# Opening the first sequence with products of two weight pairs, its tokens in another order

### What does this kernel compute?

```python
def encoder_forward(x, norm_mix, w_in, ...):
    h = rmsnorm(x, norm_mix)
    z = h @ w_in
    a = pool_mixer(z[..., :POOL_WIDTH], ...) @ w_up_pool
    b = attention_branch(z[..., POOL_WIDTH:]) @ w_up_attn
    gates = sigmoid(h @ w_gate + b_gate)
    x = x + (g_a * a + g_b * b) @ w_out
    h = rmsnorm(x, norm_ffn)
    x = x + (silu(h @ w_ffn_gate) * (h @ w_ffn_up)) @ w_ffn_down
    return rmsnorm(x, norm_final)
```

### Which lines change?

In the first sequence only:

- the four low token tiles and the norm's gain are loaded first, then weight pair 0, then the four high tiles; each tile has a semaphore and, in this sequence, buffers that don't overlap (the first sequence has its own places for the tiles, the sums and the gain);
- the 28 parts are made kind by kind: A11 and A12 of all four token pairs, then S2 and A22, then S1, S3, S4;
- the products of pairs 0 and 1 are taken in the order 0, 2, 7, 9, 1, 3, 4, 5, 6, 8, 10, 11, 12, 13, with the first nine placed between the transposes; A11 and A12 of pair 1 (products 7 and 9) go to bank 6;
- the four sums of the last token pair are made by VectorE and not by GpSimd;
- TensorE waits for the identity alone and not for all four constants.

```diff
-ALL_BANKS = 21
+OPENING = (0, 2, 7, 9, 1, 3, 4, 5, 6, 8, 10, 11, 12, 13)
+PLACE = {m: k for k, m in enumerate(OPENING)}
+IN_FRONT = 9
+FIRST_PARTS = ([(part, p) for p in range(4) for part in ("A11", "A12")]
+               + [("S2", 0), ("A22", 0), ("A22", 1), ("S2", 1), ("A22", 2), ("A22", 3), ("S2", 3), ("S2", 2)]
+               + [("S1", p) for p in range(4)] + [(part, p) for part in ("S3", "S4") for p in (0, 1, 3, 2)])
+FIRST_BANKS = (0, 1, 6, 2, 3, 4, 5, 7, 1, 2, 3, 4, 5, 7, 1, 2, 3, 4, 5, 7, 2, 3, 4, 5, 4, 5, 7, 4)
...
+        def bank_of(s, n, b):
+            return 6 if s == 0 and n == 1 and b == 0 else bank0(n) + b
...
             def first_tokens(s):
 
-                load_tokens(s, 0)
-                sp.dma_start(gain1[:, :], norm_mix.partition_broadcast(P)).then_inc(gmix_in, 16)
-                load_tokens(s, 1)
+                halves = range(2) if s else (0,)
+                load_tokens(s, 0, halves)
                 if s == 0:
+                    load_tokens(s, 1, halves)
+                sp.dma_start(gain1[s][:, :], norm_mix.partition_broadcast(P)).then_inc(gmix_in, 16)
+                if s:
+                    load_tokens(s, 1)
+                load_tokens(s, 2, halves)
+                if s == 0:
+                    load_tokens(s, 3, halves)
                     load_pair(s, 0)
-                load_tokens(s, 2)
+                    for p in range(4):
+                        load_tokens(s, p, (1,))
...
         @block.gpsimd
...
                 if s == 0:
-                    mix_first(s, 0)
-                    mix_last(s, 0)
-                    mix_first(s, 1)
-                    mix_last(s, 1)
+                    (t1, t2), (b11, b12, b21, b22) = t_of(s, 0), quarters_of(s, 0)
+                    next11, _, next21, _ = quarters_of(s, 1)
                     first_pair_sum(s, 0)
-                    leading_lows(s, 0, (0,))
-                    mix_first(s, 2)
-                    mix_last(s, 2)
+                    low_part(s, 0, b11)
                     second_pair_sum(s, 0)
                     third_pair_sum(s, 0)
-                    mix_first(s, 3)
-                    mix_last(s, 3)
-                    leading_lows(s, 0, (1, 2, 3))
+                    low_part(s, 2, b21)
+                    mix_first(s, 0)
+                    low_part(s, 7, next11)
+                    mix_first(s, 1)
+                    low_part(s, 9, next21)
+                    mix_first(s, 2)
+                    low_part(s, 1, t2[:, :, :])
+                    for p in range(3):
+                        mix_s3(s, p)
+                    pool.wait_ge(t_made, due("t_made", s, 3))
+                    low_part(s, 3, b12)
+                    fourth_pair_sum(s, 0)
+                    low_part(s, 4, t1[:, :, :])
+                    low_part(s, 5, b21)
+                    for p in range(3):
+                        mix_s4(s, p)
+                    low_part(s, 6, b22)
...
         @block.tensor
         def _(pe):
-            pe.wait_ge(const_in, 16 * 4)
+            pe.wait_ge(ident_in, 16)
...
             def front_products(s):
 
                 if s == 0:
-                    part_transposes(s, range(21, 25))
+                    part_transposes(s, range(8))
                     leading_product(s, 0, 0)
-                    part_transposes(s, range(25, 28))
                     leading_rest(s, 0, 0)
+                    pair_product(s, 2)
+                    pair_product(s, 7)
+                    part_transposes(s, range(8, 11))
+                    pair_product(s, 9)
+                    part_transposes(s, range(11, 16))
                     pair_product(s, 1)
-                    pair_product(s, 2)
+                    part_transposes(s, range(16, 24))
                     pair_product(s, 3)
+                    pair_product(s, 4)
+                    pair_product(s, 5)
+                    part_transposes(s, range(24, 28))
+                    pair_product(s, 6)
...
             for s in range(SEQS):
                 if s == 0:
-                    first_stats(s, 0)
-                    first_stats(s, 1)
-                    part_his(s, range(7))
-                    first_stats(s, 2)
+                    for p in range(4):
+                        first_stats(s, p, (0,))
+                    part_his(s, range(4))
                     operand_hi(s, 0)
-                    part_his(s, range(7, 14))
-                    first_stats(s, 3)
-                    part_his(s, range(14, 18))
+                    first_stats(s, 0, (1,))
+                    part_his(s, range(4, 6))
+                    operand_hi(s, 2)
+                    part_his(s, range(6, 8))
+                    first_stats(s, 1, (1,))
+                    first_product(s, 0)
+                    first_stats(s, 2, (1,))
+                    first_stats(s, 3, (1,))
+                    operand_hi(s, 7)
+                    operand_hi(s, 9)
                     operand_hi(s, 1)
-                    part_his(s, range(18, 24))
-                    operand_hi(s, 2)
+                    first_product(s, 1)
+                    part_his(s, range(8, 11))
                     operand_hi(s, 3)
+                    part_his(s, range(11, 16))
+                    operand_hi(s, 4)
+                    part_his(s, range(16, 24))
+                    operand_hi(s, 5)
+                    operand_hi(s, 6)
                     part_his(s, range(24, 28))
...
                 if s == 0:
-                    for t in range(4):
-                        first_norm(s, t)
-                    part_los(s, range(7))
-                    for t in (4, 5):
-                        first_norm(s, t)
-                    part_los(s, range(7, 14))
-                    for t in (6, 7):
-                        first_norm(s, t)
-                    part_los(s, range(14, 28))
-                dve.wait_ge(const_in, 16 * 4)
+                    for p in range(4):
+                        first_norm(s, 2 * p)
+                    part_los(s, range(6))
+                    first_norm(s, 1)
+                    part_los(s, range(6, 8))
+                    for p in range(1, 4):
+                        first_norm(s, 2 * p + 1)
+                    last_pair_first()
+                    part_los(s, range(8, 11))
+                    last_pair_third()
+                    part_los(s, range(11, 14))
+                    last_pair_fourth()
+                    part_los(s, range(14, 20))
+                    after_product(s, 1)
+                    part_los(s, range(20, 24))
+                    after_product(s, 3)
+                    after_product(s, 4)
+                    part_los(s, range(24, 28))
+                dve.wait_ge(const_in, 16 * 3)
```

More of the change, by code:

```diff
@@ L161, with place, placed, mix_count @@
     HI2.setdefault(_key, []).append(_n + 1)
-ALL_BANKS = 21
+OPENING = (0, 2, 7, 9, 1, 3, 4, 5, 6, 8, 10, 11, 12, 13)
[5 more added lines that the diff above has]
+FIRST_BANKS = (0, 1, 6, 2, 3, 4, 5, 7, 1, 2, 3, 4, 5, 7, 1, 2, 3, 4, 5, 7, 2, 3, 4, 5, 4, 5, 7, 4)
+PARTS_AT = (FIRST_PARTS, [(part, p) for p in range(4) for part in TR_ORDER])
+PART_AT = [{key: f for f, key in enumerate(parts)} for parts in PARTS_AT]
+TILES_AT = [{key: n for n, key in enumerate(keys)} for keys in ([(p, e) for e in range(2) for p in range(4)],
+                                                              [(p, e) for p in range(4) for e in range(2)])]
+def place(s, m):
+    return m if s or m >= len(OPENING) else PLACE[m]
+def placed(s, k):
+    return k if s or k >= len(OPENING) else OPENING[k]
+def mix_count(s, part, p):
+    c = ("S1", "S2", "S3", "S4").index(part)
+    if s:
+        return 4 * p + c + 1
+    return (2 * p + 1, 2 * p + 2, 7 + p, 10 + p)[c]
 def tr_bank(s, n):
-    return n % 8 if s == 0 and n < ALL_BANKS else TR_BANK[n]
+    return TR_BANK[n] if s else FIRST_BANKS[n]
 EARLY = {1: (0, 1), 2: (2, 3), 3: (4, 5), 4: (6, 7), 5: (8, 9), 6: (10, 11), 7: (12, 13, 14), 8: (15, 16), 9: (17, 18),
@@ L185, with slot_of @@
 LEAD = 3
-def slot_of(m):
+def slot_of(s, m):
     if m < FRONT:
-        return (2, 3, 1, 0)[m % RING]
+        return (2, 3, 1, 0)[place(s, m) % RING]
     return RING if m == FRONT else (1, 0, 2, 3)[(m - FRONT - 1) % RING]
 PER_SEQ = {
-    "ssx_ready": 8, "stdx_ready": 8, "ss_ready": 16, "std_ready": 16, "xn_ready": 16, "mix_made": 16, "tr_full": 28, "shi_ready": 28, "s_ready": 28,
+    "ssx_ready": 8, "stdx_ready": 8, "ss_ready": 16, "std_ready": 16, "xn_ready": 16, "mix_made": 12, "tr_full": 28, "shi_ready": 28, "s_ready": 28,
     "fill_full": 16, "a21_ready": 5, "sum_made": 20, "hi2_ready": 31, "pure_ready": 21, "low_ready": 10,
@@ L214 @@
             "uh_in": 8, "mix_stored": 8, "xr_in": TT, "st_in": 1,
-            "xh_in": 1}
-DMA_SEMS.update({f"x_in{p}": 2 if p else 1 for p in range(4)})
+            }
+DMA_SEMS.update({f"xl_in{p}": 1 for p in range(4)})
+DMA_SEMS.update({f"xh_in{p}": 1 for p in range(4)})
 DMA_SEMS.update({f"tiles_stored{q}": 2 for q in range(4)})
```

(138 more changed lines are left out.)

48 lines of the change are left out of this document (24 added, 24 removed).

### Where does the old version spend its time?

How to read it: one execution, slowest core, us unless ns; L and a number is a source line. 1 busy time by engine, 2 the same in 40 slices (tenths; PEclk the granted TensorE clock), 3 DMA queues, 4 the chain that set the end, 5 groups by cost and what they waited for, 6 DMA issues and landing times. The chain is left out here.

```text
span 2550.1 us, 33035 instructions
## 1 busy us (share of the span) xinstructions
PE 2501.7 (98%) x11924; PEld 2058.9 (81%) x11924; DVE 1281.0 (50%) x1779; ACT 1036.3 (41%) x2000; POOL 1714.3 (67%) x1274
## 2 busy tenths in 40 slices
PE   6999999999999999999989999999999999999998
PEld 5788878788888888888778888788888888888887
DVE  6752546654422222378877535556553222224758
ACT  5334554444433233345552245534454233233445
POOL 7666446644888888756667754564458888887543
PEclk9999999999999999999999999999999999999999
DMA  3544455472233333374443434565622333335644
GB/s 132 162 138 142 154 162 175 163 256 86 72 109 101 103 108 100 130 228 152 139 153 117 151 106 158 158 184 165 240 86 84 105 106 100 108 103 162 193 124 144
DMA packets 329024, 354.40 MB, mean 139 GB/s; under 512 B 30368, under 2 KB 236064, under 8 KB 327328
## 3 DMA queue, kind: packets, MB, share of 16 engines
q1 hardware_dynamic: 327136, 347.99, 43.1%
q10 hardware_dynamic: 1728, 4.30, 0.5%
HBM read 250.85 MB, written 101.38 MB: 138 GB/s over the span
## 5 line engine op out<-in xcount | busy, mean ns | idle before, releaser
L1152 PE MATMUL ps<-S,t_hi 128*128 128x512 f32 (+2 forms) x2336 | 916.6, 392 | 7.8 <-DVE v L2120 3.5
L1154 PE MATMUL ps<-S,t_lo 128*128 128x512 f32 (+2 forms) x2336 | 904.5, 387 | 0.0
L1153 PE MATMUL ps<-S,t_hi 128*128 128x512 f32 (+2 forms) x2336 | 903.8, 387 | 0.0
L1152 PEld LDWEIGHTS ps<-S,t_hi 128*128 128x128 f32 x2336 | 439.4, 188 | 102.7 <-issue 11.7
L1154 PEld LDWEIGHTS ps<-S,t_lo 128*128 128x128 f32 x2336 | 439.4, 188 | 90.2
L1153 PEld LDWEIGHTS ps<-S,t_hi 128*128 128x128 f32 x2336 | 439.9, 188 | 85.9 <-issue 1.0
L936 POOL TENSOR_TENSOR t_lo<-wraw,t_hi 128x512 fp32r<-128x512 f32 x185 | 246.8, 1334 | 199.5 <-ACT t_hi L1634 196.3
L936 POOL TENSOR_TENSOR t_lo<-wraw_ff,t_hi 128x512 fp32r<-128x512 f32 x225 | 292.8, 1302 | 82.5 <-ACT t_hi L1634 78.4
L936 POOL TENSOR_TENSOR t_lo<-R,t_hi 128x512 fp32r<-128x512 f32 x154 | 220.7, 1438 | 180.3 <-ACT t_hi L1634 180.2
L1634 ACT CAST t_hi<-wraw_ff 128x512 fp32r<-128x512 f32 x225 | 139.9, 624 | 370.3 <-PE ps L1154 369.0
L1152 PE MATMUL ps<-t_hi,d_hi 128*128 128x512 f32 x616 | 241.6, 392 | 1.3 <-POOL t_lo L936 1.3
(11 more groups left out here) (172 smaller groups left out, 3921.2 us busy)
## 6 DMA issues: line engine op xcount, KB each, us to landing
d_raw<-d_rows SPq DMA_DIRECT2D x154, 256.0 KB, 3.3
d_rows<-act_f SPq DMA_DIRECT2D x110, 256.0 KB, 2.1
wraw_ff<-w_ffn_up SPq DMA_DIRECT2D x44, 512.0 KB, 4.6
R<-w_ffn_down SPq DMA_DIRECT2D x88, 256.0 KB, 3.4
wraw<-w_in SPq DMA_DIRECT2D x42, 512.0 KB, 5.6
sp_rows<-gst SPq DMA_DIRECT2D x80, 256.0 KB, 2.4
wraw_ff<-w_ffn_gate SPq DMA_DIRECT2D x40, 512.0 KB, 5.1
wo_raw<-w_out SPq DMA_DIRECT2D x36, 512.0 KB, 4.2
```

The source lines that it names most:

```text
L1152: nc.tensor.matmul(o_ps, w[0], r[0], start=begins, stop=False, skip_group_check=True)
L1153: nc.tensor.matmul(o_ps, w[0], r[1], start=False, stop=False, skip_group_check=True)
L1154: return nc.tensor.matmul(o_ps, w[1], r[0], start=False, stop=ends, skip_group_check=True)
```

### How fast was the old version?

| | before |
|---|---|
| median of 3 runs | 2553.64 us |
| the profiled execution's own time | 2551.9 us |
| its span in the trace | 2550.1 us |
| TensorE matmul busy | 2501.7 us (98%) |
| VectorE busy | 1281.0 us (50%) |
| ScalarE busy | 1036.3 us (41%) |
| GpSimd busy | 1714.3 us (67%) |
| mean granted TensorE clock | 0.995 |

### What was predicted before the run?

GpSimd was taken as the opening's bound: its low half near 60 us plus five products ends product 13 at 73.7, 6.5 us sooner; rope jobs may take back half a microsecond, so 6 us less: 2547.6 us, range 2542 to 2553.

### What happened to the run time?

New time over old: 1.0056, so slower.

| | before | after |
|---|---|---|
| median | 2552.71 us (4 runs) | 2566.78 us (2563.24 to 2569.1, 4 runs) |
| the profiled execution's span | 2550.1 us | 2564.6 us |
| TensorE matmul busy | 2501.7 us | 2509.2 us |
| mean granted TensorE clock | 0.995 | 0.994 |
| GpSimd busy | 1714.3 us | 1706.8 us |

The kernel is slower: the ratio is 1.0056, with a 95% interval of 1.0038 to 1.0073. The spans differ by 14.5 us.

What follows compares the result with a forecast made beforehand.

Steps and rivals of the forecast that it cites:

- The end follows the first fourteen products one to one: Whole kernel: TensorE sets the end, and everything behind the first fourteen products (pairs 0 and 1) follows their finish one to one.
- A11 starts at about 18 us and the wait is filled with other products: Opening: A11 of pair 0 starts at 18 us; A12 and the same two of pair 1 fill the wait for the sums.
- GpSimd becomes the bound: Opening: about 29 GpSimd operations up to the low half for S2 of pair 1, begun at 13 us, end near 60.
- TensorE's work from there is small, 34 us: Opening, from A11's start: nine products of 2.73 us and twenty parts of about 0.45 are 34 us.
- The rope jobs may take back half a microsecond: First two pairs: VectorE's rope jobs, waiting for the 28 splits, may hold the banks and take back half a microsecond.
- The way to the other side: Opening: GpSimd operations meeting VectorE's take 2.0 us each; low half at 73 us, product 13 ends at 87, time 2560 us.
- The other bound: Opening: if all GpSimd operations took 1.28 us, the gain would be near 12 us.

### Why was the prediction wrong?

The prediction was 2547.6 us, 6 us faster; measured were 2566.78 us, 14 us slower, a ratio of 1.0056 (1.0038 to 1.0073).

**Main cause.** The change lets TensorE take each kind of part in turn, and puts product 1 (which needs S2 of all four token pairs) ahead of the transposes of S1 and S3. In every trace here TensorE's matmuls ran in the order of the program, so at 40.3 us it stood idle for 3.69 us until the last S2 part had gone through ScalarE and VectorE, with S1 already made; then ScalarE and VectorE stood idle for all of product 1; then TensorE waited 2.91 us for the last S3 part. With the transposes of S1 and S3 put before product 1 the kernel took 2556.4 us, 10.4 us less. Behind each such stall of this kernel the granted clock was also half for most of the next product: with the gaps filled by transposes that nobody reads, and the order left as it was, the kernel took 2559.7 us, 7.1 us less. The two overlap, since without the stall there is no slow product: where the order was put right, TensorE was idle for 3.2 us less and busy for 7.5 us less before the fifteenth product. With that order, one rope job moved and one sum moved, the kernel took 2553.5 us, the time before.

**The end follows the first fourteen products one to one: right.** The product behind them started 14.3 us later (94.49 and not 80.15 us), and the span is 14.5 us longer. It holds to about 3 us: from that start to the end it was 2470.0 us before and 2470.1 after, and 2471.6 to 2473.2 in the other four kernels' traces.

**A11 starts at about 18 us and the wait is filled with other products: right.** Product 0 began at 18.34 us. By 40.3 us four products and 16 parts were done; at full clock that is an estimated 4 x 2.73 + 16 x 0.41 = 17.5 us of work (three parts took 1.23 us in the trace before), where the kernel before had done 25 parts by then, 10.3 us. So the opening was about 7 us ahead, and that is the gain that was forecast. It was lost, and 14 us more, between 40 and 94 us.

**"GpSimd becomes the bound": this step failed.** The sum counted GpSimd's 29 operations at 1.57 us, allowed 1.5 us of waiting for ScalarE, and took every other engine as ahead of it. From 10 to 40 us an operation took 22.96 / 16 = 1.44 us, so the rate was no worse than assumed. The waiting was: 2.46, 8.33 and 5.31 us, 16.1 us in place of 1.5, for high halves that ScalarE could make only behind the parts. So the low half for S2 of pair 1 ended at 71.5 us and not near 60. Nor did TensorE wait for it: product 8, which uses it, began at 74.84 us, right behind product 6. And with the three placements put right that low half came at 61.8 us, near the forecast, while product 8 began at 65.14, behind a wait for VectorE. The bound was a round trip, TensorE to ScalarE to VectorE and back to TensorE, once for each kind of part, and no total of one engine shows it.

**"TensorE's work from there is small, 34 us": mis-sized.** It was taken at full clock and without a gap. From 18.34 us to the start of product 8 at 74.84 TensorE was busy for 44.7 us and idle for 11.8. Behind gaps of 1.45 to 3.69 us the clock was 0.50 to 0.67, and a product took up to 5.3 us; the busy time up to the end of the fourteenth product was 8.5 us above the one before. The Trainium skill, "TensorE: Matmul & The Clock Gate", Part 1, says of the clock "the default state is throttled, and activity releases the throttle". The traces here agree: the clock was 0.50 in product 1 behind an idle 3.69 us, and 1.00 in the same product when the gap was filled. The kernel before paid this too, in its mean clock of 0.83 from 10 to 40 us, but almost only on transposes and not on products; the prediction read that number and didn't carry it over.

**"The rope jobs may take back half a microsecond": mis-sized.** Products 10, 11 and 12 waited 0.41, 0.43 and 2.73 us for VectorE, 3.6 us together, and product 12 behind the longest of them took 4.4 us. So the five products behind the front took 19.65 us (74.84 to 94.49) and not 13.7. The largest wait is due to one rope job of 2.75 us put ahead of two sums. With it moved behind them that wait was gone and the kernel took 2562.8 us, 4.0 us less, part of which is clock; its four times overlap those of the kernel after.

**The way to the other side** that was named, GpSimd slowed by VectorE to 2.0 us an operation and 2560 us, had the side right and the mechanism wrong: the operations were no slower than before. The other bound, a gain near 12 us if all operations took 1.28 us, doesn't follow from the sum: 29 x 1.28 + 1.5 from 13 us ends at 51.6, and TensorE's own work at 18 + 34 = 52, which with five products gives 65.7, over 14 us sooner.

**What of the forecast gain stays out of reach so far.** Even with the three placements put right the fifteenth product began at 80.98 us and not at 73.7, with TensorE still idle for 12.2 us between 10 and 81 us. The longest of these waits are about 2.5 us before product 0 and 2.3 us before product 7.

### What carries over to other kernels?

When work is reordered on an engine that runs in program order, follow each handover round the engines and ask of each wait: what lies behind it in the queue that could run now? A total of busy time per engine doesn't show such a stall; a forecast from totals is a lower bound. Where other engines wait for what comes behind the next product, count a TensorE gap like those here (1.45 to 3.69 us) as one that can cost twice, once as idle time and once as a product at half the clock. Where that product is followed by a wait for another engine anyway, the half clock can cost nothing, as behind product 6 here.

### What was not expected of the hardware?

The clock fell after short gaps. Idle times of 2.10, 2.35, 3.69 and 2.91 us were followed by stretches at 0.67, 0.64, 0.50 and 0.53, though the clock had been 1.00 in the busy stretch before the first three and 0.94 before the last; so were those of 1.45 us (before product 6, at 0.64) and 2.73 us (before product 12, at 0.51). Gaps of 0.4 us (before products 10 and 11) and of 0.77 us (before product 2) left it at 1.00. It also differed between executions of the same instructions: behind the wait of 2.9 us before product 3 the clock was 0.53 in the kernel after, while the first matmuls of the same product ran at full rate in the kernel with the rope job moved (clock 1.00 from 50 to 60 us, behind a wait of 2.92 us), and product 12 ran at half clock in the kernel after and at full clock in the one with S1 and S3 transposed first, behind waits of 2.73 and 2.74 us; in that kernel the 1.45 us before product 6 left the clock at 1.00 as well. Which of the two a gap gives can't be told from its length alone in these traces.

Work that nobody reads made a kernel faster: 130 transposes of the identity took 7.1 us off it.
